# A decoder layer on eight cores: the next pass's projections placed beside the merges and the down projection

**Profile.** One profiled execution on the slowest core, in us unless ns is written; L12 is line 12 of the kernel. 1 busy time (PEld: TensorE's weight loads), 2 busy tenths in 40 slices (PEclk: granted clock), 3 DMA queues, 4 the chain that ended last, 5 costly groups with the idle time before them and its releaser, 6 DMA issues.

```text
span 2152.2 us, 27448 instructions; the slowest of 8 cores (2141.5 to 2152.2 us)
## 1 busy us (share of the span) xinstructions
PE 1495.9 (70%) x8636; PEld 739.3 (34%) x8636; DVE 988.0 (46%) x1936; ACT 709.4 (33%) x1257; POOL 343.0 (16%) x368
## 2 busy tenths in 40 slices
PE   1648852433577956995797499579848967795695
PEld 1424531232233422442343244234414423352342
DVE  0432244521144654726455373744546454454563
ACT  1432121310144523513453251345415224451340
POOL 1220110100022230003213000321300022122001
PEclk9767565655688987997999699889969988897798
DMA  9688556999835232443224144321413432121342
GB/s 179 123 196 192 132 124 180 197 213 224 221 90 139 80 98 95 145 152 118 79 79 118 59 147 159 125 98 60 132 65 118 157 137 103 60 109 42 120 153 98
DMA packets 66286, 275.11 MB, mean 128 GB/s; under 512 B 8402, under 2 KB 30418, under 8 KB 39202
## 3 DMA queue, kind: packets, MB, share of 16 engines
q1 hardware_dynamic: 52130, 227.09, 30.6%
q0 software_dynamic: 14016, 46.27, 14.1%
HBM read 264.14 MB, written 59.40 MB: 150 GB/s over the span
## 4 chain that ended last, share of the span: by engine, by line
PE 55%; DMA 16%; DVE 13%; issue 7%; ACT 5%; POOL 3%; SPq 1%; DVEq 0%; ACTq 0%; POOLq 0%
PE pb L437 20%; PE pb L444 17%; PE pb L754 7%; DMA sb_wbuf<-W 6%; DMA Wb<-sb_wbuf 3%; DVE sp_rg L1014 2%; DMA sb_masks<-masks 2%; DVE sb_stat L987 2%; PE pb L481 2%; PE pb L483 2%; POOL sb_rs L1270 2%; DVE sp_gt L1035 1%; DMA hs<-ss_s0f 1%; DMA ss_s0f<-s 1%; DMA sb_xtok<-xtok 1%
## 5 line engine op out<-in xcount | busy, mean ns | idle before, releaser
L437 PE MATMUL pb<-sp_ke,sb_wbuf 128*128 128x512 bf16 x1408 | 311.0, 384 | 5.9 <-ACT sp_ke L931 5.9
L444 PE MATMUL pb<-sb_wbuf,sb_xTb 128*128 128x512 bf16 x1152 | 287.8, 401 | 0.0
L437 PE MATMUL pb<-sb_xTb,sb_wbuf 128*128 128x512 bf16 x896 | 218.9, 406 | 13.7 <-DVE sp_gt L1006 9.2
L437 PEld LDWEIGHTS pb<-sp_ke,sb_wbuf 128*128 128x128 bf16 x1408 | 139.0, 99 | 177.0 <-issue 15.4
L444 PEld LDWEIGHTS pb<-sb_wbuf,sb_xTb 128*128 128x128 bf16 x1152 | 109.9, 102 | 129.5 <-issue 25.2
L754 PE MATMUL pb<-sb_wbuf,sp_bufA 128*128 128x512 bf16 x704 | 152.6, 379 | 0.0
L1268 POOL TENSOR_SCALAR sb_rs<-sb_mv 128x1 f32<-128x1 f32 x35 | 22.7, 650 | 803.2 <-DVE sb_mv L989 803.2
L437 PEld LDWEIGHTS pb<-sb_xTb,sb_wbuf 128*128 128x128 bf16 x896 | 91.6, 104 | 132.3 <-issue 42.9
L850 ACT ACTIVATE sb_tg<-pb 128x512 f32<-128x512 f32 x108 | 64.3, 595 | 178.5 <-PE pb L444 178.4
L1072 DVE TENSOR_TENSOR sb_eT<-sb_eT,sb_masks 128x512 bf16<-128x512 bf16 x136 | 67.1, 510 | 104.6 <-ACT sb_eT L870 102.2
L444 PE MATMUL pb<-sb_wbuf,sp_kb 128*128 128x512 bf16 x256 | 86.8, 510 | 31.3 <-DVE sp_x L1167 31.3
(11 more groups left out here) (239 smaller groups left out, 2559.3 us busy)
## 6 DMA issues: line engine op xcount, KB each, us to landing
sb_wbuf<-Wb SPq DMA_DIRECT2D x140, 1024.0 KB, 4.8
sb_wbuf<-W POOLq DMA_DIRECT2D x35, 1024.0 KB, 15.7
Wb<-sb_wbuf SPq DMA_DIRECT2D x35, 1024.0 KB, 11.2
sb_xtok<-xtok SPq DMA_DIRECT2D x17, 512.0 KB, 7.3
ss_s0f<-s SPq DMA_DIRECT2D x16, 512.0 KB, 3.7
hs<-ss_s0f SPq DMA_DIRECT2D x16, 512.0 KB, 3.5
y<-sp_x SPq DMA_DIRECT2D x16, 512.0 KB, 2.6
sb_xTb<-xT POOLq DMA_DIRECT2D x4, 1024.0 KB, 8.3
```

Of the source, the lines that this page charges most:

```text
L437: ins = pe.matmul(pb[b][:, 0:n], lhsT=w[:, k, c4 * 128:(c4 + 1) * 128], rhs=rhs(k), start=(k == 0), stop=(k == 7))
L444: ins = pe.matmul(pb[b][0:m, :], lhsT=lhs(k), rhs=w[:, k, :], start=(k == 0), stop=(k == 7))
```

**Old kernel.**

| what | before |
|---|---|
| median of 3 runs | 2159.47 us (2153.2 to 2338.34) |
| the profiled execution: time, span of its slowest core | 2153.29 us, 2152.2 us |
| spans of its cores | 2141.5 to 2152.2 us |
| busy: TensorE / VectorE / ScalarE / GpSimd | 70% / 46% / 33% / 16% |
| chain that ended last | PE 55%, DMA 16%, DVE 13%, issue 7%, ACT 5%, POOL 3% |

**Computes.**

```python
def trunk_layer(x, attn_fn, hgrn_fn, conv_buf, lb, w_in_l, norm_g_l, w_out_l, ln1_g_l, ln1_b_l,
                w_up_l, conv_w_l, conv_b_l, w_down_l, ln2_g_l, ln2_b_l):
    ...
    qa, ka, va, hq, hf, hi, hg, ga, gb = split_columns(x @ w_in_l)
    o_attn, attn_state = attn_fn(...)          # 128-key sliding window, meta tokens, sinks
    q, k, v, log_f = hgrn_gates(hq, hf, hi, lb)
    o_hg, hg_state = hgrn_fn(q, k, v, log_f)   # chunks of 64, state 128x128 per head, 8 heads
    o_hg = rms_norm(o_hg.reshape(B, T, HG_VWIDTH), norm_g_l).astype(x.dtype) * jax.nn.silu(hg)
    merged = jax.nn.sigmoid(ga) * o_attn + jax.nn.sigmoid(gb) * o_hg
    x = layer_norm(DEEPNORM_ALPHA * x + merged @ w_out_l, ln1_g_l, ln1_b_l)
    ffn_out, conv_state = conv_ffn(x, conv_buf, w_up_l, conv_w_l, conv_b_l, w_down_l)
    x = layer_norm(DEEPNORM_ALPHA * x + ffn_out, ln2_g_l, ln2_b_l)
    return x, attn_state, hg_state, conv_state

def hgrn_prompt(q, k, v, log_f):
    ...
    b = jnp.cumsum(log_f, axis=2)
    b_last = b[:, :, -1:]
    q_d = q * jnp.exp(b)
    k_d = k * jnp.exp(-b)
    k_end = k * jnp.exp(b_last - b)
    ...
```

**Patch.** There is one list of steps for all passes. From pass 1 on, while a further pass follows: its keys, values and queries stand between the rows of the merges (with the output projection in two rounds, one for each half of its columns); its `hf`/`hq` and the preparation of its heads stand between the groups of the down projection; transposes of heads 4 to 7 and the second layer norms stand in the next mixers. The preparation is cut into `lna` (logarithm, scan) and `lnb` (the rest), with the next head's `lna` ahead of a head's `lnb`. GpSimd's `1 - F` becomes part of a VectorE operation, so that GpSimd keeps the casts of a head; the `ga` gate's `+1` and the first norm's inverse root go from GpSimd to ScalarE. The `ga` gates come ahead of `hg` and `gb`. The feed-forward activations (`hT`) move into other buffers, x is double buffered, and token rows come in halves.

```diff
+    def ln_steps(h0):
+        out = [[("lna", h0)]]
+        for h in range(h0, h0 + 4):
+            out.append(([("lna", h + 1)] if h < h0 + 3 else []) + [("lnb", h)])
+        return out
...
+    def merge(st, nxt):
+        r = rows(st)
+        ku, kd, vu, kv = keys(nxt) if nxt else ([], [], [], [])
+        put(st, ("unit", U_O), ("mrg", r[0]), ("mtr", r[0]))
+        for n, j in enumerate(r):
+            if n + 1 < len(r):
+                put(st, ("mrg", r[n + 1]))
+            put(st, ("wo", j, 0))
+            if nxt:
+                put(nxt, *(ku if n == 0 else []), kd[n])
+            if n + 1 < len(r):
+                put(st, ("mtr", r[n + 1]))
+        put(st, ("unit", U_O + 1))
+        for n, j in enumerate(r):
+            put(st, ("wo", j, 1), ("ln1", j))
+            if nxt:
+                put(nxt, *(vu if n == 0 else []), kv[n])
+            if n:
+                put(st, ("xb", r[n - 1]), ("xtr", r[n - 1]))
+        for half in range(2):
+            if nxt:
+                u, q = queries(half)
+                put(nxt, *u, *q)
+            if half == 0:
+                put(st, ("xb", r[-1]))
+        put(st, ("xtr", r[-1]))
...
+    def down(st, nxt):
...
+        f_unit(nxt, 0)
+        f_unit(nxt, 1)
+        a, b = ln_steps(0), ln_steps(4)
+        for g in (0, 1, 2):
+            put(st, ("unit", U_DN + g))
+            for n, j in enumerate(rows(st)):
+                put(st, ("dn", 0, g, j))
+                if n % 2 and a:
+                    put(nxt, *a.pop(0))
+        for h in range(4):
+            put(nxt, ("ket", h))
+        f_unit(nxt, 2)
+        f_unit(nxt, 3)
+        for g in (3, 4, 5):
...
+                put(st, ("dn", 1, g - 3, j))
+                if n % 2 and b:
+                    put(nxt, *b.pop(0))
+
+    begin(0)
+    mixers(0)
+    merge(0, 0)
+    up(0)
+    down(0, 0)
+    put(0, ("ln2", 4))
+    begin(1)
+    for st in range(1, NST):
+        nxt = st + 1 if st + 1 < NST else 0
+        mixers(st)
+        merge(st, nxt)
+        up(st)
+        down(st, nxt)
+    put(NST - 1, *[("ln2", j) for j in range(4)])
...
+                    b = fill(RING_K if st else RING_M, ("ke", st, h), G["ke"], st, h)
...
+                    b = fill(RING_N if st else RING_ALL, ("dn", st, chh, j), G["res2"], st, chh, j) if kg == 0 else bank_of["dn", st, chh, j]
...
+                    if kind == "ga":
...
+                        act.activation(out=t["TA"][:, row(st, j), half * 512:(half + 1) * 512], in_=tg[n % 2][:], func=AF.Identity, bias=one[:], scale=1.0
...
+                    act.activation(out=rs[n][:], in_=mv[n][:, 1:2], func=AF.Ln, bias=epsln[:], scale=1.0).then_inc(*G["ln_lv"].up(st, j))
+                    act.wait_ge(*G["ln_lv"].at(st, j))
+                    act.activation(out=rs[n][:], in_=rs[n][:], func=AF.Exp, scale=-0.5).then_inc(*G["ln_rs1"].up(st, j))
...
-                    dve.wait_ge(*G["k1"].at(st, h))
-                    dve.tensor_tensor(out=F[:, :], in0=F[:, :], in1=enb[:, :], op=ALU.mult).then_inc(*G["K"].up(st, h))
+                    dve.scalar_tensor_tensor(out=F[:, :], in0=F[:, :], scalar=1.0, in1=enb[:, :], op0=ALU.subtract, op1=ALU.mult, reverse0=True).then_inc(*G["K"].up(st, h))
...
-                    pool.tensor_scalar(out=F[:, :], in0=F[:, :], scalar1=-1.0, scalar2=1.0, op0=ALU.mult, op1=ALU.add).then_inc(*G["k1"].up(st, h))
```

More of the change, by code:

```diff
@@ L59, in build_weight_units, with step_order @@
     return W.reshape(NU_W, 128, 4096)
-def step_order(st):
+def step_order():
     o = []
-    rows = [0, 1, 2, 3] if st else [3, 4]
-    def f_unit(i, late):
-        o.append(("unit", U_F + i))
-        for h in (2 * i, 2 * i + 1):
[L72 to L155, removed]
-    return o
@@ L159, with put, rows, f_unit @@
-ORDER = [step_order(st) for st in range(NST)]
-UNITS = [(st, s[1]) for st in range(NST) for s in ORDER[st] if s[0] == "unit"]
+    def put(st, *steps):
+        o.extend((st, s) for s in steps)
+    def rows(st):
+        return [0, 1, 2, 3] if st else [3, 4]
+    def f_unit(st, i):
+        put(st, ("unit", U_F + i))
+        for h in (2 * i, 2 * i + 1):
+            put(st, ("hf", h), ("hq", h))
+    def ln_steps(h0):
[3 more added lines that the diff above has]
+        return out
@@ new lines, in keys, with queries, weave, begin @@
+    def keys(st):
+        return [("unit", U_KD)], [("kd", i) for i in range(4)], [("unit", U_KV)] + [("kvm",)] * (st == 0), [("kv", j) for j in (range(4) if st else (2, 3, 4))]
+    def queries(half):
+        return [("unit", U_Q + half)], [("q", 4 * half + i) for i in range(4)]
+    def weave(st, a, b):
+        for n in range(max(len(a), len(b))):
+            if n < len(a):
+                put(st, *a[n])
+            if n < len(b):
+                put(st, *b[n])
+    def begin(st):
+        f_unit(st, 0)
+        f_unit(st, 1)
+        ku, kd, vu, kv = keys(st)
+        put(st, *ku)
+        weave(st, [[k] for k in kd], ln_steps(0))
+        put(st, *vu, *kv)
+        f_unit(st, 2)
+        f_unit(st, 3)
+        weave(st, [[("ket", h)] for h in range(4)], [])
+        (u0, q0), (u1, q1) = queries(0), queries(1)
+        weave(st, [u0 + q0[0:2], q0[2:4], u1 + q1[0:2], q1[2:4]], ln_steps(4))
@@ new lines, in mixers @@
+    def mixers(st):
+        dense = []
+        for half in range(2):
+            dense += [[("unit", U_HI + half)] * (n == 0) + [("hi", half, j)] for n, j in enumerate(range(4 if st else 5))]
+        for kind, u, half in (("ga", U_GA, 0), ("ga", U_GA, 1), ("hg", U_HG, 0), ("gb", U_GB, 0), ("hg", U_HG, 1), ("gb", U_GB, 1)):
+            dense += [[("unit", u + half)] * (n == 0) + [(kind, half, j)] for n, j in enumerate(rows(st))]
+        items = [(j, k) for j in (range(4) if st else (3,)) for k in range(4)]
+        back = []
+        for n, (j, k) in enumerate(items):
+            back.append([("meta", j)] * (k == 0) + [("sc", j, k)] + ([("av",) + items[n - 1]] if n else []))
+        if st:
+            heads = [s for m in range(4) for s in ([("hga", m)], [("hgo", m), ("hgu", m)])]
+            rest = back[8:] + [[("av",) + items[-1]]]
+            back = back[:8] + [s for pair in zip(heads, rest) for s in pair] + rest[len(heads):]
+            for n in range(4):
+                back[n].append(("ket", 4 + n))
+        else:
+            back += [[("av",) + items[-1], ("hgu", 0)]] + [[("satt", n)] for n in range(4)]
+            back = [[("ket", h)] for h in range(4, 8)] + [[] for _ in range(4)] + back + [[("hgu", 1)], [("hgu", 2)], [("str",), ("hga", 3)]]
+            back += [[] for _ in range(len(dense) - len(back))] + [[("hgo", 3), ("hgu", 3), ("hga", 4)]]
+            back += [[("sb", b)] for b in range(16)] + [[("hgo", 4)]]
+        for n in range(max(len(dense), len(back))):
+            if st > 1 and n % 4 == 0 and n < 16:
+                put(st - 1, ("ln2", n // 4))
+            if n < len(dense):
+                put(st, *dense[n])
+            if n < len(back):
+                put(st, *back[n])
@@ new lines, in up, with dn @@
+    def up(st):
+        for ci, (kind, m) in enumerate(UP_CHUNKS):
+            if ci % 4 == 0:
+                put(st, ("unit", U_UP + ci // 4))
+            put(st, (kind, m))
+            if kind == "u" and m:
+                put(st, ("gelu", m - 1))
+            if kind == "u" and m == NFF - 1:
+                put(st, ("gelu", m))
+    def down(st, nxt):
+        def dn(g):
+            put(st, ("unit", U_DN + g), *[("dn", g // 3, g % 3, j) for j in (rows(st) if st else (4,))])
+        if not nxt:
+            for g in range(6):
+                dn(g)
+            return
+        f_unit(nxt, 0)
[12 more added lines that the diff above has]
+        for g in (3, 4, 5):
+            put(st, ("unit", U_DN + g))
+            for n, j in enumerate(rows(st)):
+                put(st, ("dn", 1, g - 3, j))
+                if n % 2 and b:
+                    put(nxt, *b.pop(0))
@@ L161 @@
+    begin(0)
[12 more added lines that the diff above has]
+    put(NST - 1, *[("ln2", j) for j in range(4)])
+    return o
+ORDER = step_order()
+UNITS = [(st, s[1]) for st, s in ORDER if s[0] == "unit"]
 SLOT = {su: i % NWB for i, su in enumerate(UNITS)}
 INDEX = {su: i for i, su in enumerate(UNITS)}
-GATES = [(st,) + s for st in range(NST) for s in ORDER[st] if s[0] in ("hg", "gb", "ga")]
+GATES = [(st,) + s for st, s in ORDER if s[0] in ("hg", "gb", "ga")]
@@ L164 @@
 GATE = {g: n for n, g in enumerate(GATES)}
-ITEMS = [(st,) + s[1:] for st in range(NST) for s in ORDER[st] if s[0] == "sc"]
+ITEMS = [(st,) + s[1:] for st, s in ORDER if s[0] == "sc"]
 ITEM = {it: n for n, it in enumerate(ITEMS)}
@@ L279, in _build @@
         nhalf = sb("nhalf", [128, 1], F32)
+        one = sb("one", [128, 1], F32)
+        epsln = sb("epsln", [128, 1], F32)
         wbuf = [sb(f"wbuf{i}", [128, 8, 512], BF16) for i in range(NWB)]
@@ L295, in _build @@
         Sbf = sb("Sbf", [128, 8, 128], BF16)
-        xTb = sb("xTb", [128, 8, 512], BF16)
```

(121 more changed lines are left out.)

448 lines of the change are left out of this document (220 added, 228 removed).

**Predicted.** TensorE's waits for VectorE bound merges, down projection and next beginning: 215 us to about 155, 60 for each of three transitions, 180, plus perhaps 20; 2153 - 200 gives 1953 us, range 1890 to 2020.

**Effect.** The edit saved 8.7% of the run time.

The kernel after takes 1970.18 us (median of 4 runs, 1967.02 to 2037.67) against 2158.4 us before; the ratio is 0.913, 95% interval 0.9104 to 0.9157. The profiled execution's span went from 2152.2 to 1970.2 us. Runs in which one die's cores ran at a lower clock are left out of the comparisons; where only one undisturbed run is left, its time stands without an interval.

The account below looks back on a forecast made before the run.

Parts of the forecast that it names:

- TensorE waits for VectorE in the merges and at the heads, and that time can be won: From 1150 us on, TensorE waited 73.1 us for merged rows and 68.6 us for prepared heads; stages of 215 us hold 134.6.
- 60 us for each of three transitions, and perhaps 20 more, 1953 us in all: Merges, down projection and next beginning: 215 us becomes about 155, 180 over three; pass 1's head order and root perhaps 20.
- That the 60 us are the overlap: Per transition, 60 us from keys, values, queries in the merges' 42 idle us and heads beside the down projection.
- Down projection and heads 80 us: Down stretch: at least about 72 us of TensorE work, some 51 us of VectorE in a late-starting ScalarE chain; 80 expected.
- Merges 70 us with the keys, values and queries in them, in idle time, against 73: Merges: about half of the beginning's 65.24 us TensorE work goes into 42 idle us; 70 us expected with it.
- a fixed row-by-row chain with room in it: Merges keep their row-by-row chain and its layer norms; 73 us with TensorE busy 31.02 leaves 42 idle.
- The root on ScalarE as part of the 20 us won: Merges: root on ScalarE, together with the finer head order in pass 1's beginning, gives perhaps 20 us more.
- Mixers 5 us longer by the second norms: Second norms, about 16 us of VectorE work, go to mixers where VectorE has 99 - 46.5 us free: 5 us lost.
- The other side, late heads holding up every queue for 2220 us: TensorE, ScalarE, SyncE's weight queue stand behind late heads; 90 us more per transition, 2220 us; slower has chance 0.03.

**Why the prediction was right.**

The main cause: TensorE's waits for merged rows and prepared heads were filled or removed, and three parts share the 188 us. With no overlap across passes, and with the passes beginning in their old order, the kernel took 2104.5 us: 54 us under the 2158.4 before, of which the merges, 67.7 to 54.6 us in each of four passes, make 52. ("Merges" is the stretch from the first transpose of a merged row to the up projection.) With the finer order of the heads it took 2057.1 us: another 47. The overlap of a pass with the next brought it to 1970.2 us: 87, the largest part. The two kernels in the middle have one run each, and the first two parts are good to some 3 us. The parts are as measured in this order; no run has the overlap with the old order of the heads.

- *TensorE waits for VectorE in the merges and at the heads, and that time can be won.* Right. From pass 2's merges on, the waits for merged rows fell from 73.1 to 16.9 us and for prepared heads from 68.6 to 2.0 us; in the stretch of the down projection and the heads TensorE is busy for 70.5 of 73.3 us.
- *60 us for each of three transitions, and perhaps 20 more, 1953 us in all.* The time lay in the range, 17 us over, with errors that cancelled. In pass 3 the merges and the stretch of the down projection and the next pass's heads (the down stretch) together became 66 us shorter (213.1 to 147.5) and the mixers 16 longer: 50 for a transition and 150 for the three, not 180. For the rest the prediction had 20, and some 32 came: the last pass's merges, which have no further pass beside them, gave 14 (68.0 to 54.4), pass 0 and the up projections together 10, pass 1's beginning 24 (99.1 to 74.6, up to the first scores), of which its mixers took 15 back (101.5 to 116.7).
- *That the 60 us are the overlap.* This step failed, and that the sum still came out is luck in part: with the overlap gone 101 of the 188 us stayed, and the overlap itself was worth 87, not 180. What the prediction left out is what the new order inside a stage gives to every pass, in the merges and in the heads.
- *Down projection and heads 80 us.* Mis-sized: 73.3 us. The chain through ScalarE and VectorE was hidden almost whole behind the matmuls.
- *Merges 70 us with the keys, values and queries in them, in idle time, against 73.* Mis-sized: counted as the prediction did, from VectorE's first merge operation, they take 78.2 us on the slowest core (74.2 from the first transpose; the mean of the eight cores is 70.9). The idea of a fixed row-by-row chain with room in it was wrong. Without the added matmuls the new merges take 55 us, with all four rows merged first, the norms in a second round and the token rows loaded earlier. So the added matmuls were not free; putting them back behind the down projection cost 26 us in all, some 9 for each transition, where the idle time alone would say 28.
- *The root on ScalarE as part of the 20 us won.* Wrong in sign. It holds up the cast of the row before. With the root and the heads' `1 - F` back on GpSimd the last pass's merges, where only the root differs, took 48.7 us instead of 54.3, and the kernel 1958.7 (0.9064 of the time before, 0.9046 to 0.9082, against 0.913).
- *Mixers 5 us longer by the second norms.* Mis-sized: 16 us longer (pass 4's, 101.5 to 117.6). The norms cost 6 or 7 of them: with the norms narrowed to 16 columns the mixers took 111.6 us. Pass 1's mixers, which hold no second norms, grew as well, from 101.5 to 116.7 us; with no overlap and the old order of the heads they took 108.9. So the rest comes with the finer order of the heads and with something else that changed in the mixers; which, stays open.
- *The other side, late heads holding up every queue for 2220 us.* It did not come: VectorE prepared the heads in step with the down projection.

Of the two halves of the overlap, one needs the other. The heads beside the down projection alone brought the kernel from 2057.1 to 1996.7 us, 60 of the 87. The keys, values and queries beside the merges alone gained some 4 us (2051.5 us on one core, 2056.1 on the same core with no overlap at all): they had been the work that filled TensorE's time while VectorE prepared the heads, and where they left TensorE stood idle, 17.7 us in the down stretch and 34 in the mixers against 9.8 and 24.2. With the heads beside the down projection they gained 26.

**What to carry to other kernels.**

Before work is moved into a wait, look at what it fills where it stands now; moving it pays when the place it leaves gets other filler (here the down projection). And split a gain before it is believed: the same change with the overlap left out showed that over half of it came from the order inside a stage, and from loads that come earlier. In a queue that runs in order, moving a small operation to a less busy engine can cost: what counts is what then stands behind it, and on what it waits.

**What the runs showed that was not expected.**

The first norm's root is 0.29 + 0.20 us of work on ScalarE and 1.5 to 1.9 us on GpSimd, and yet with it on ScalarE a row in the merges took longer, 9.0 and 7.4 us against 5.7 and 6.2; the trace puts this down to the order on ScalarE. The Trainium skill, "PSUM — Partial Sum Buffer", section "Engine vs sequencer instructions", has it that the queues of ScalarE, VectorE and GpSimd are strictly first in, first out; the trace agrees, a cast whose input was ready at 1474.88 us started at 1481.91, behind the root.

The product behind `1 - F` takes 1.10 us on VectorE in both of its forms, though the product before it, of the same shape, takes 0.68. In the kernel after GpSimd casts beside it, but for one execution on each core, where the cast had ended:

```profile
1264.59 0.61 POOL L1396 CAST sp_bufA<-sp_gt 128x512 bf16<-128x512 f32 x1 [178.23 <-DVE sp_gt L1116]
...
1265.41 0.68 DVE L1126 SCALAR_TENSOR_TENSOR sp_gt<-sp_gt,sp_rg 128x512 f32<-128x512 f32 x1
...
1618.19 0.68 DVE L1116 TENSOR_TENSOR sp_gt<-sp_gt,sp_rg 128x512 f32<-128x512 f32 x1
...
1619.01 0.87 POOL L1396 CAST sp_bufA<-sp_gt 128x512 bf16<-128x512 f32 x1 [1.60 <-DVE sp_gt L1116]
1619.32 1.10 DVE L1126 SCALAR_TENSOR_TENSOR sp_gt<-sp_gt,sp_rg 128x512 f32<-128x512 f32 x1
```

Over the eight cores the 248 executions with a cast beside them took 1.09 to 1.10 us, the 8 without one 0.68; in the kernel before it is the same, 248 and 8. So the trace ties the longer time to the cast, though no run took the cast away. The Trainium skill, "GPSIMD Engine Reference", section "1. Specifications", lists GpSimd's interfaces to SBUF, the on-chip memory, as shared with VectorE, with contention for VectorE operations of two SBUF inputs; these rows fit that.
